# Expert down products in four column groups of 32 slots

### Which function is being tuned?

```python
def expert_block(args):
    tok, wt, e = args
    xb = t[tok]
    y = (jax.nn.silu(xb @ w_gate[e]) * (xb @ w_up[e])) @ w_down[e]
    return y * wt[:, None].astype(y.dtype)
...
out = jax.ops.segment_sum(ys.reshape(P, D), tok_buf, num_segments=N)
```

### What does the change do?

The slots of both experts were two groups of 64 columns of the stationary operand `hhT`. They become four groups of 32, two for each expert. Rows, banks, waits and signals are the same, and there are twice as many products of half the width.

```diff
                     for h in range(2):
                         bank = mbank_of(l, p, ("down", h))
                         for c in range(2):
-                            for j in range(2):
-                                r = slice(j * SLOTS, (j + 1) * SLOTS)
-                                last = mm(bank[r], hhT[:, c, r], wdn[2 * parity + j][:, c, h * 512:(h + 1) * 512],
+                            for quarter in range(4):
+                                r = slice(quarter * P // 4, (quarter + 1) * P // 4)
+                                last = mm(bank[r], hhT[:, c, r],
+                                          wdn[2 * parity + quarter // 2][:, c, h * 512:(h + 1) * 512],
                                           start=c == 0, stop=c == 1)
                         last.then_inc(mfilled(("down", h)), 1)
```

### What does the profiler show before the change?

The page is one execution under the profiler, slowest core; times in us unless marked ns, Lnnn a source line. Parts: engine busy times, 40 slices in busy tenths (PEclk is TensorE's granted clock), DMA queues, the critical chain, the costliest instruction groups (busy, mean ns, idle before and its releaser), DMA issues.

```text
span 1150.4 us, 16808 instructions
## 1 busy us (share of the span) xinstructions
PE 1108.8 (96%) x4924; PEld 605.1 (53%) x4924; DVE 672.7 (58%) x1584; ACT 372.5 (32%) x811; POOL 59.2 (5%) x113
## 2 busy tenths in 40 slices
PE   7999999999799999999999999999996999999997
PEld 4854556556564444444457545555465644444443
DVE  4336765467685555555552377655776765555555
ACT  5226331114433333333252163311243433333332
POOL 1000000000007000000000000000000160000001
PEclk9999999999999999999999999999997999999999
DMA  9031024500329999999641300245005299999993
GB/s 351 1 111 36 1 73 147 219 1 1 131 89 384 419 421 422 422 422 422 275 157 36 112 1 1 74 146 220 0 2 219 83 403 421 422 421 422 423 421 122
DMA packets 50925, 243.20 MB, mean 211 GB/s; under 512 B 6512, under 2 KB 16784, under 8 KB 25520
## 3 DMA queue, kind: packets, MB, share of 16 engines
q1 hardware_dynamic: 50048, 240.78, 52.5%
q0 software_dynamic: 384, 1.31, 0.3%
q10 hardware_dynamic: 432, 0.38, 0.1%
HBM read 240.36 MB, written 2.10 MB: 211 GB/s over the span
## 4 chain that ended last, share of the span: by engine, by line
PE 86%; DVE 8%; issue 2%; ACT 2%; DVEq 1%; POOLq 0%; DMA 0%; ACTq 0%
PE ps L2758 19%; PE ps L2296 12%; PE ps L2784 10%; PE ps L2564 9%; PE ps L2286 7%; PE ps L2719 6%; PE ps L2264 5%; PE ps L2720 5%; PE ps L2418 3%; PE ps L2612 2%; PE ps L2379 2%; PE ps L2323 2%; DVE xlo L2009 1%; PE ps L2387 1%; PE ps L2329 1%
## 5 line engine op out<-in xcount | busy, mean ns | idle before, releaser
L2758 PE MATMUL ps<-wgu,xw 128*64 128x512 f32 x1024 | 225.3, 592 | 0.2
L2123 DVE TENSOR_TENSOR X<-ps,X 128x512 f32<-128x512 f32 x253 | 154.4, 681 | 6.9 <-issue 6.1
L2296 PE MATMUL ps<-hT,ring 128*128 128x512 f32 x352 | 156.8, 595 | 0.0
L2758 PEld LDWEIGHTS ps<-wgu,xw 128*64 128x64 f32 x1024 | 73.4, 137 | 145.8 <-issue 144.2
L2784 PE MATMUL ps<-wdn,hhT 128*64 128x512 f32 x512 | 116.9, 598 | 0.0
L965 ACT ACTIVATE xw<-xgT 128x512 f32 (+1 forms) x132 | 81.9, 624 | 107.7 <-issue 92.8
L2564 PE MATMUL ps<-ring,yT 128*128 128x512 f32 x256 | 114.8, 596 | 0.6 <-DVE X L1519 0.6
L2719 PE MATMUL ps<-yhi,Wt 128*128 128x512 f32 x256 | 106.6, 416 | 0.2
L2296 PEld LDWEIGHTS ps<-hT,ring 128*128 128x128 f32 x352 | 64.6, 190 | 69.8 <-issue 69.8
L2720 PE MATMUL ps<-ylo,Wt 128*128 128x512 f32 x256 | 100.9, 394 | 0.0
L2144 DVE SCALAR_TENSOR_TENSOR ylo<-ps,ws,yhi 128x512 fp32r<-128x512 f32 x64 | 48.1, 751 | 63.9 <-ACTq L1361 63.4
(11 more groups left out here) (364 smaller groups left out, 1352.3 us busy)
## 6 DMA issues: line engine op xcount, KB each, us to landing
wgu<-in_w_gate SPq DMA_DIRECT2D x64, 1024.0 KB, 10.8
wgu<-in_w_up SPq DMA_DIRECT2D x64, 1024.0 KB, 13.4
wdn<-in_w_down SPq DMA_DIRECT2D x64, 1024.0 KB, 13.7
ring<-in_w_in SPq DMA_DIRECT2D x8, 1024.0 KB, 6.5
ring<-in_w_mix_out SPq DMA_DIRECT2D x12, 512.0 KB, 6.3
w_kv<-in_xa_w_kv SPq DMA_DIRECT2D x4, 1024.0 KB, 8.8
ring<-in_w_in SPq DMA_DIRECT2D x2, 2048.0 KB, 15.0
ring<-in_w_in SPq DMA_DIRECT2D x2, 1536.0 KB, 13.6
```

What stands on the lines that cost most here:

```text
L2123: tt(xh, bank, xh, ALU.add).then_inc(mfreed((what, n)), 1)
L2296: last = mm(bank, w[:, c, c0:c0 + P], hT[:, c, :], start=c == 0, stop=c == KD - 1)
L2758: last = mm(bank[r], xw[:, c, j, 0:SLOTS], wgu[2 * parity + j][:, :, c, :], start=c == 0, stop=c == KD - 1)
```

### How long did it take before?

| what | value |
|---|---|
| time, median of 3 runs | 1153.92 us (1152.64 to 1154.4) |
| time of the profiled execution | 1152.26 us |
| its span in the profile | 1150.4 us |
| TensorE matmul busy | 1108.8 us (96%) |
| TensorE weight load busy | 605.1 us (53%) |
| VectorE busy | 672.7 us (58%) |
| ScalarE busy | 372.5 us (32%) |
| mean granted TensorE clock | 0.988 of full speed |
| HBM read | 240.36 MB, 211 GB/s over the span |

### Faster or slower?

The kernel needs nearly the same time, 0.35% more.

The kernel took 1157.80 us (median of 18 runs, 1156.17 to 1162.9) against 1153.93 us for the kernel before (18 runs). The ratio is 1.0035, 95% interval [1.0025, 1.0045], so the change cost 3.9 us, small but clear of the noise. The profiled execution took 1156.27 us with a span of 1154.5 us, 4.1 us longer than before.

What follows compares the result with a forecast made beforehand. The prediction took TensorE to bound both expert loops, with the transfers full as well. It added 30 x 0.2 = 6 us for changes of shape to 1153.92 us and forecast 1160 us, range 1154.5 to 1172.

Steps and rivals of the forecast that it cites:

- TensorE sets the time of the expert loop: Both expert loops: TensorE busy for all 79.00 us at full clock, so anything added to a down stage is paid once per step.
- Four groups run side by side as two did: Down stage: four column groups expected to overlap as two already do; if not, half a microsecond per step gives 1170 us.
- the doubled loads and products hide: Down stage: twice as many loads and products, of half the width, hide behind the streams; streaming is not shortened.
- What costs is the change of width: Down to gate and up: 128x32 now meets 128x64, a change of shape at 15 boundaries per layer, 30 in all.
- The size: Per boundary from down to gate and up: 0.15 to 0.20 us plus 0.05, reckoned as 30 x 0.2 = 6 us.
- The 0.05: Per boundary: an estimated 0.05 us for starting and ending four groups in place of two.
- The price of 0.15 us: Lower price of a change of shape, read from the down stage's 0.15 us over its eight passes.
- The price of 0.20 us: Upper price of a change of shape; the first bring-back product takes 0.43 us where the next take 0.23.
- The rival: Down to gate and up: 32 to 64 columns empties nothing, 3.58 and 6.87 us stand, 1154 us; within 0.2% given 0.2.

### Why was the prediction right?

The forecast was 1160 us, in a range of 1154.5 to 1172, and slower with a chance of 0.75. The kernel took 1157.8 us, 3.9 us more than before.

The main cause: after the change TensorE goes from products 32 columns wide (the columns of the stationary operand) to products 64 columns wide once per step (two experts; 16 steps in each of the two layers), where the gate and up products follow the down products, and that costs 0.14 to 0.15 us each time. The gate and up stage, which was not edited, grew from 6.87 to 7.02 us; there are 30 such places, and 30 x 0.14 = 4.2 us. With gate and up made in four groups of 32 as well, so that the width no longer changes there, the stage was back at 6.87 us and the kernel at 1153.8 us, although it had three times as many added products as the change.

- *TensorE sets the time of the expert loop, so whatever is added is paid.* This held. TensorE was busy for all of a 79 us stretch before and after, and the 0.14 us per step account for the 4.1 us by which the profiled span grew.
- *Four groups run side by side as two did, and the doubled loads and products hide.* This held. The down stage took 3.57 us, against 3.58, with 32 product records in place of 16. With all expert products 32 columns wide, 64 records of gate and up went through in the 6.87 us of the former 32.
- *What costs is the change of width, not the number of instructions.* This held, and the dose shows it: three kernels added eight product records per step each (a product stands in the trace as two records). With the first down bank alone in groups of 32 there is one change between 32 and 64 per step, and it cost 4.1 us; with the second bank alone there are two, and they cost 10.2 us; with the first half of the contraction in each bank there are three, and they cost 13.3 us. With the first bank alone the boundary lies inside the down stage, and the cost moved there (3.72 us) while gate and up were at 6.87 us again.
- *The size: 0.15 to 0.20 us per change plus 0.05 for starting and ending four groups, taken as 0.2 in all and 6 us in sum.* This was the mis-sized term. The change cost 0.14 to 0.15 us. The 0.05 came from no row of the trace, and it was not there: the down stage even lost 0.01. The price of 0.15 us came from the down stage's own entry, which takes 3.58 us where its eight passes are 3.43, and it was the right one. The price of 0.20 us came from the entry of the bring-back (the products that take the previous step's rows to their tokens), where the width goes from 64 to 128 columns; it was not the one for 32 and 64. That first product takes 0.43 us, and the prediction set it against 0.23, where the row next to it has 0.24.
- *The rival, that the way from 32 to 64 empties nothing and the time stays at 1154 us.* It fell: that way costs 0.14 to 0.15 us, and the opposite way 0.14.

In the trace the change of width shows as weights that are no longer loaded ahead. Before, the first gate weights were loaded 0.40 us ahead of the first gate product; after, both start together, and the load engine had been idle for 0.84 us instead of 0.31.

The Trainium skill's page "TensorEngine Tiling (Array Packing)", section Tiling Modes, says that changing the tiling mode, and not just the tile, drains TensorE. The runs agree in that each change between 32 and 64 columns cost 0.14 to 0.15 us; that the array is emptied in this time is not shown by itself.

What stays open is how much of the 0.15 us is the emptying of the array and how much the load that no longer hides. The trace of the changed kernel gives a part of the answer: the first gate products start 0.54 us after the last down products, against 0.43 before, so 0.11 us more passes before gate loads and products begin, and these products then last 0.65 us instead of 0.60. A load takes 137 ns at 64 columns and 109 at 32, and the two directions differ by only 0.01 us, so the length of the load alone doesn't set the price. No run took the two apart.

### What carries over to other kernels?

Narrower column groups save no time where the groups already fill the array, since each group still streams the same columns. Count the places where the product's width changes: on a busy TensorE each change between 32 and 64 cost 0.14 to 0.15 us here, with f32 products over 512 columns, the only kind tried. So neighbouring stages should share a width, and products of unlike width should be sorted together and not alternated. When an edited stage keeps its length, look at the stage behind it, because the cost may be booked there.

### What did the runs show of the hardware?

- Twice as many loads and products, in four column groups, hid entirely: 64 products of 32 columns in 6.87 us, one every 107 ns, each 592 ns long.
- Weight loads of f32 got shorter by less than their width: 190 ns for 128 columns (in most of the other f32 stages of this kernel), 137 for 64 and 109 for 32.
- A change between 32 and 64 columns cost the same in either direction to within 0.01 us, and three in one stage added up in full: 0.43 us.
